# Ten slots instead of six for the first blocks of w_in, and the 32-token tile in seventh place

## The edit

The blocks 6 to 9 of w_in get slots of their own: one in the place that `w_out`'s block 0 takes later, three in the buffer V' (`vp`), which is filled later. The first ten blocks so have ten slots; blocks 10 to 15 go to the slots of blocks 0 to 5, and from 16 on six slots go round as before. GpSimd issues blocks 6 to 9 when the tile in place 8 of the input order has landed. The 32-token tile moves from place 8 to place 6 (`HALO`), so that a core's own tiles 6 and 7 come at places 7 and 8; the orders on TensorE, ScalarE and VectorE follow, and the transposes of the 32 tokens are done at i == 5. The multiplications of group 2, `ua(2, 0)`, move from i == 6 to i == 5.

```diff
@@ -108,6 +109,21 @@
 WIN_COL = ([c for j in range(8) for c in (24 + j, 16 + j)] + [c for j in range(8) for c in (j, 8 + j)]
            + list(range(32, 40)))
+
+
+def win_slot(q):
+
+    return q if q < 10 else (q - 10) % NWIN
+
+
+def win_turn(q):
+
+    return 1 if q < 10 else 2 + (q - 10) // NWIN
+
+
+def win_prev(q):
+
+    return q - 10 if q < 16 else q - NWIN
 def win_free(S, q):
@@ -209,6 +225,7 @@
         cv0 = at[0]
         at[0] += 32768
+        WIN += [place("wine%d" % i, (KT, 128), BF16, (wx0, cv0 + 15872, cv0 + 19968, cv0 + 24064)[i]) for i in range(4)]
         C = place("c", (64, 128), F32, cv0)
         VP = place("vp", (64, 132), BF16, cv0 + 15872)
         SP_ = place("sprime", (64, 256), BF16, cv0)[:, :, 0:128]
@@ -269,7 +286,8 @@
         OSD = [vcol("osq", 7 * i + 5) for i in range(8)]
         ORS = [vcol("osq", 7 * i + 6) for i in range(8)]
         d_x = [S.d_x0, S.d_x1, S.d_x2, S.d_x3]
-        d_win = [S.d_win0, S.d_win1, S.d_win2, S.d_win3, S.d_win4, S.d_win5]
+        d_win = [S.d_win0, S.d_win1, S.d_win2, S.d_win3, S.d_win4, S.d_win5, S.d_wine0, S.d_wine1, S.d_wine2,
+                 S.d_wine3]
         d_dg = [S.d_dg0, S.d_dg1]
         d_wout = [S.d_wout0, S.d_wout1, S.d_wout2, S.d_wout3]
         d_vd = [S.d_vd0, S.d_vd1, S.d_vd2]
@@ -279,17 +297,18 @@
         def x_src(i):
-            if i < 8:
-                return xo_q[i]
-            return xp_d[1008:1040, :] if i == 8 else xp_d[(i - 9) * 128:(i - 8) * 128, :]
+            if i < 9:
+                return xp_d[1008:1040, :] if i == HALO else xo_q[i - (i > HALO)]
+            return xp_d[(i - 9) * 128:(i - 8) * 128, :]
         TB = 6
         def tr_dst(i, k0):
-            if i < 8:
-                return HNT[:, k0:k0 + 8, i * 128:i * 128 + 128], 128
-            if i == 8:
+            if i == HALO:
                 return HNTP[:, k0:k0 + 8, 1008:1040], 32
+            if i < 9:
+                o = (i - (i > HALO)) * 128
+                return HNT[:, k0:k0 + 8, o:o + 128], 128
             n = 112 if i == 16 else 128
             return HNTP[:, k0:k0 + 8, (i - 9) * 128:(i - 9) * 128 + n], n
@@ -312,17 +331,18 @@
                 ins.then_inc(S.t_tr, 1)
             def win_wait(q):
-                e.wait_ge(d_win[q % NWIN], 16 * (q // NWIN + 1))
+                e.wait_ge(d_win[win_slot(q)], 16 * win_turn(q))
             def proj(q, out, rhs, k0=0, k1=KT):
                 for k in range(k0, k1):
-                    ins = e.matmul(out, lhsT=WIN[q % NWIN][:, k, :], rhs=rhs(k), start=(k == 0), stop=(k == KT - 1))
+                    ins = e.matmul(out, lhsT=WIN[win_slot(q)][:, k, :], rhs=rhs(k), start=(k == 0), stop=(k == KT - 1))
                 return ins
             def glu_part(kind, j, i, n=1):
-                e.wait_ge(S.a_tr, i + n)
-                e.wait_ge(S.v_tr, i + n)
+                last = i + n - 1
+                e.wait_ge(S.a_tr, last + 1 + (last >= HALO))
+                e.wait_ge(S.v_tr, last + 1 + (last >= HALO))
                 h, o = i // 4, 128 * (i % 4)
                 if i == 4 and j == 1:
                     e.wait_ge(S.a_ub if kind == "ub" else S.v_v, u_n(0, 0))
@@ -381,11 +401,13 @@
                 glu_part("ua", 0, i)
                 if i == 5:
                     ub(2, 0)
-                elif i == 6:
-                    ua(2, 0)
-                transposes(i + 1)
+                if i < 7:
+                    transposes(i + 1 + (i == 6))
                 glu_part("ub", 1, i)
                 glu_part("ua", 1, i)
+                if i == 5:
+                    transposes(7)
+                    ua(2, 0)
             halo(0)
             halo(1)
             T_AT = {2: (None, 9), 3: (10, 11), 4: (12, 13), 5: (14, 15), 6: (16, None), 7: (None, None)}
@@ -656,18 +678,23 @@
                 root(i)
             sigmoid_b(0, 0)
             sigmoid_b(1, 0)
-            for i in range(6, 9):
-                squares(i)
-                copy_t(i - 1)
-                root(i)
+            squares(6)
+            copy_t(5)
+            root(6)
+            squares(7)
+            copy_t(6)
+            root(7)
+            sigmoid_b(2, 0)
+            squares(8)
+            copy_t(7)
+            root(8)
             squares(9)
-            squares(10)
-            sigmoid_b(2, 0)
+            copy_t(8)
             sigmoid_b(0, 1)
-            copy_t(8)
             sigmoid_b(1, 1)
             sigmoid_h(0)
             sigmoid_h(1)
+            squares(10)
             root(9)
             root(10)
@@ -912,15 +939,15 @@
                 copy_t(i - 1)
                 scale(i)
             glu(2, 0)
+            copy_t(8)
+            prep(9)
             glu(0, 1)
-            copy_t(8)
             glu(1, 1)
             e.wait_ge(S.d_flag, 16)
             glu_h(0)
             glu_h(1)
-            prep(9)
+            scale(9)
             prep(10)
-            scale(9)
             scale(10)
             prep(11)
@@ -1180,10 +1207,10 @@
         @block.gpsimd
         def _(e):
             def load_win(q):
-                if q >= NWIN:
-                    sem, v = win_free(S, q - NWIN)
+                if q >= 10:
+                    sem, v = win_free(S, win_prev(q))
                     e.wait_ge(sem, v)
-                e.dma_start(out=WIN[q % NWIN], in_=win_d[WIN_COL[q]]).then_inc(d_win[q % NWIN], 16)
+                e.dma_start(out=WIN[win_slot(q)], in_=win_d[WIN_COL[q]]).then_inc(d_win[win_slot(q)], 16)
             def load_wout(cc):
                 e.dma_start(out=WOUT[cc], in_=wout_d[cc * 128:(cc + 1) * 128, :]).then_inc(d_wout[cc // 4], 16)
@@ -1208,20 +1235,19 @@
             for q in range(2, NWIN):
                 e.wait_ge(d_win[q - 2], 16)
                 load_win(q)
-            for q in range(NWIN, 9):
+            e.wait_ge(S.d_x0, 48)
+            for q in range(NWIN, 10):
                 load_win(q)
             e.dma_start(out=wga, in_=wga_d).then_inc(S.d_wga, 16)
             e.dma_start(out=wgx, in_=wgx_d).then_inc(S.d_wgx, 16)
             e.dma_start(out=dg4, in_=dg4_d).then_inc(S.d_dg4, 16)
-            for q in range(9, 19):
+            for q in range(10, 22):
+                if q == 19:
+                    e.wait_ge(S.v_hb, 17)
+                    e.wait_ge(S.a_sq, 17)
+                    taps(0)
+                    taps(1)
                 load_win(q)
-            e.wait_ge(S.v_hb, 17)
-            e.wait_ge(S.a_sq, 17)
-            taps(0)
-            taps(1)
-            load_win(19)
-            load_win(20)
-            load_win(21)
             for j in range(8):
                 if j > 0:
                     cast_xc(True, j - 1, 0)
@@ -1269,7 +1295,7 @@
                 if i >= 4:
                     e.wait_ge(S.a_sq, i - 3)
                     e.wait_ge(S.v_hb, i - 3)
-                if 2 <= i < 8:
+                if 2 <= i < 9:
                     e.wait_ge(d_x[(i - 2) % 4], 16 * ((i - 2) // 4 + 1))
                 e.dma_start(out=XS[i % 4][0:rows(i), :], in_=x_src(i)).then_inc(d_x[i % 4], 16)
```

More of the change, by code:

```diff
@@ L26 @@
 NT = 17
+HALO = 6
 SEMS = (
-    "v_on t_t1 t_t2 v_t1 v_t2 v_one d_vd2 v_xo d_dg4 d_wout0 d_wout1 d_wout2 d_wout3 d_dg0 d_dg1 t_np v_np v_row d_x0 d_x1 d_x2 d_x3 d_vecs d_flag d_npre d_wga d_wgx "
+    "d_wine0 d_wine1 d_wine2 d_wine3 v_on t_t1 t_t2 v_t1 v_t2 v_one d_vd2 v_xo d_dg4 d_wout0 d_wout1 d_wout2 d_wout3 d_dg0 d_dg1 t_np v_np v_row d_x0 d_x1 d_x2 d_x3 d_vecs d_flag d_npre d_wga d_wgx "
     "d_win0 d_win1 d_win2 d_win3 d_win4 d_win5 d_pw d_npost d_xe0 d_xe1 d_out0 d_out1 "
@@ L248, in build_program @@
         WHOME = ([wx0, cb0, dg40, dg40 + 4096, wg0]
-                 + [win0 + (win_q("gc", m) % NWIN) * 4096 for m in range(2, 7)] + [cv0 + m * 4096 for m in range(6)])
+                 + [win0 + win_slot(win_q("gc", m)) * 4096 for m in range(2, 7)] + [cv0 + m * 4096 for m in range(6)])
         XE = [place("xe%d" % i, (D,), F32, hnt0 + i * 16384) for i in range(2)]
@@ L261, in rows @@
         def rows(i):
-            return 32 if i == 8 else 128
+            return 32 if i == HALO else 128
         SQ = [vecs[0:rows(i), VC["ssq"] + 3 * i:VC["ssq"] + 3 * i + 1] for i in range(NT)]
```

## What the kernel has to compute

```python
h = concatenate([meta, x], axis=1)                  # (4, 2064, 2048) float32
hn = rms_norm(h, pre_norm_w)
z = hn @ w_in + b_in                                # w_in: 2048 x 5120, here 40 blocks of 128 columns
# columns of z: x_lru | g_lru | u_conf (value, gate) | g_conf, the parts 1024 wide (u_conf 2048)
xc = causal_depthwise_conv(x_lru, lru_conv_w, lru_conv_b)            # width 4
y_lru = rg_lru(xc, ...) * silu(g_lru)                                # linear recurrence over tokens
v = u_conf[:, :, :1024] * sigmoid(u_conf[:, :, 1024:])
v = silu(layer_norm(causal_depthwise_conv(v, dw_w, dw_b)))           # width 31, V' in the kernel
y_conf = (v @ pw_w + pw_b) * silu(g_conf)
y = concatenate([y_lru, y_conf], axis=-1) @ w_out
h = h + rms_norm(y, post_norm_w)
```

## Where the time went without the edit

| | before |
|---|---|
| time, median of 3 runs | 633.14 us (632.57 to 633.25) |
| the profiled execution's own time | 633.56 us |
| its span on the slowest core (core 4) | 632.0 us |
| spans of the 8 cores | 626.2 to 632.0 us |
| PE busy | 584.8 us (93%) |
| VectorE (DVE), ScalarE (ACT), GpSimd (POOL) busy | 319.0, 302.2, 85.6 us |
| mean granted TensorE clock, cores 0 to 7 | 0.988 0.989 0.989 0.983 0.986 0.988 0.988 0.983 |
| HBM read | 115.82 MB |

### One profiled run, no edit

The page is one execution under the profiler, slowest core; times in us unless marked ns, Lnnn a source line. Parts: engine busy times, 40 slices in busy tenths (PEclk is TensorE's granted clock), DMA queues, the critical chain, the costliest instruction groups (busy, mean ns, idle before and its releaser), DMA issues.

```text
span 632.0 us, 10993 instructions; the slowest of 8 cores (626.2 to 632.0 us)
## 1 busy us (share of the span) xinstructions
PE 584.8 (93%) x3871; PEld 322.8 (51%) x3928; DVE 319.0 (50%) x467; ACT 302.2 (48%) x466; POOL 85.6 (14%) x129
## 2 busy tenths in 40 slices
PE   4689798499999999999999999999999999999995
PEld 2677644155555655555555555554555444444442
DVE  4356473251122465757483839397725724343453
ACT  3257576152113666666757484845996003212121
POOL 1100110000101131413131313162120000000000
PEclk9999999699999999999999999999999999999998
DMA  7996399977499544455353535149999501533342
GB/s 183 247 252 212 134 191 233 217 135 115 76 187 171 89 75 77 75 109 90 63 101 57 105 61 104 30 81 169 165 172 176 201 1 55 212 133 134 133 172 95
DMA packets 30406, 83.56 MB, mean 132 GB/s; under 512 B 11249, under 2 KB 11377, under 8 KB 26993
## 3 DMA queue, kind: packets, MB, share of 16 engines
q0 software_dynamic: 11952, 43.52, 40.6%
q1 hardware_dynamic: 18402, 39.34, 20.0%
HBM read 115.82 MB, written 10.55 MB: 200 GB/s over the span
## 4 chain that ended last, share of the span: by engine, by line
PE 66%; DMA 13%; DVE 8%; ACT 7%; issue 5%; DVEq 0%; POOL 0%; SPq 0%; ACTq 0%; POOLq 0%
PE ps L319 33%; PE ps L591 17%; DMA xs<-xo 7%; DMA win<-w_in_r 6%; PE ps L582 4%; PE ps L471 3%; DVE ip L1011 3%; PE ps L444 2%; ACT L738 1%; DVE ip L1006 1%; DVE xmp L991 1%; ACT xmp L738 1%; PE ps L310 1%; ACT rp L733 1%; PE ps L480 1%
## 5 line engine op out<-in xcount | busy, mean ns | idle before, releaser
L319 PE MATMUL ps<-hnt,win 128*128 128x512 bf16 (+2 forms) x1579 | 291.3, 339 | 20.3 <-DMA win<-w_in_r 12.8
L319 PEld LDWEIGHTS ps<-hnt,win 128*128 128x128 bf16 x1616 | 141.6, 100 | 146.8 <-issue 24.6
L821 ACT ACTIVATE jk<-ps 128x512 bf16<-128x512 f32 x32 | 19.1, 596 | 108.9 <-PE ps L591 108.7
L319 PE MATMUL ps<-hntp,win 128*128 128x32 bf16 (+2 forms) x640 | 67.8, 257 | 2.8 <-DVE hntp L869 2.4
L591 PE MATMUL ps<-wout,yl 128*128 128x512 bf16 x251 | 59.6, 379 | 0.3
L591 PE MATMUL ps<-wout,yc 128*128 128x512 bf16 x250 | 59.5, 379 | 0.3
L319 PEld LDWEIGHTS ps<-hntp,win 128*128 128x128 bf16 x640 | 44.5, 97 | 23.0 <-issue 3.0
L1186 POOL DMA_DIRECT2D win<-w_in_r x40 | 21.4, 536 | 224.1 <-PE ps L319 192.1
L1154 DVE TENSOR_TENSOR outt<-ps,npost 128x512 f32<-128x512 f32 x32 | 22.0, 690 | 44.8 <-ACT jk L821 44.7
L621 ACT ACTIVATE jk<-xs 128x2048 bf16<-128x2048 f32 (+1 forms) x17 | 32.4, 1905 | 22.8 <-DMA xs<-xo 15.2
L863 DVE SCALAR_TENSOR_TENSOR hnb<-xs,vecs,npre 128x2048 bf16<-128x2048 f32 (+1 forms) x17 | 40.0, 2351 | 1.8
(11 more groups left out here) (120 smaller groups left out, 665.6 us busy)
## 6 DMA issues: line engine op xcount, KB each, us to landing
win<-w_in_r POOLq DMA_DIRECT2D x40, 512.0 KB, 7.9
dg<-taps POOLq DMA_DIRECT2D x16, 640.0 KB, 7.8
xs<-xo SPq DMA_DIRECT2D x8, 1024.0 KB, 11.8
xs<-xp SPq DMA_DIRECT2D x8, 1024.0 KB, 10.7
wout<-w_out POOLq DMA_DIRECT2D x16, 512.0 KB, 14.8
xe<-xo SPq DMA_DIRECT2D x8, 1024.0 KB, 5.4
out<-outt SPq DMA_DIRECT2D x32, 256.0 KB, 2.3
vd<-v SPq DMA_DIRECT2D x8, 264.0 KB, 10.4
```

Source lines behind the costliest of these rows:

```text
L319: ins = e.matmul(out, lhsT=WIN[q % NWIN][:, k, :], rhs=rhs(k), start=(k == 0), stop=(k == KT - 1))
L821: e.activation(out=JK2, in_=PSB[(i % 2) * 4 + dsl], func=AF.Square, accum_out=OSQ[i][:, dsl:dsl + 1]).then_inc(S.a_osq, 1)
```

## On the chip

New time over old: 0.9884, so faster.

| | before | after |
|---|---|---|
| time, median of 4 runs each | 633.19 us (632.57 to 634.22) | 626.07 us (625.85 to 626.60) |
| ratio | | 0.9884, 95% interval 0.9871 to 0.9897 |
| time of the profiled execution | 633.56 us | 625.91 us |
| spans of the 8 cores, mean | 626.2 to 632.0 us, 628.9 | 618.7 to 624.4 us, 621.9 |
| slowest core | 4 | 1 |

What follows compares the result with a forecast made beforehand. The prediction took TensorE to bound this stretch, but for two gaps; 10.9 + 1.6 + 3.2 + 1.5 = 17.2 us, less 2 us for small waits, gave 618 us, with 8 chances in 10 between 614.5 and 624.

Steps and rivals of the forecast that it cites:

- The main cause: Ahead of the matmuls at 119.32, TensorE's 10.90 us wait for block 9 of w_in goes, its load starting earlier.
- the 17 of the forecast: Loads of blocks 6 to 9 start some 17 us earlier, about when place 8 lands, while DMA engines are little used.
- What returns as small waits, 2 us: 2 us taken off the gain: 7 MB of weights share queues with tiles 9 to 12; next blocks are wanted sooner.
- The rival named in the prediction: Early backlog delays tiles 9 and 10; TensorE waits about 20 us in pieces, clock falls, near 636 us; slower: 0.03.
- The gap of 2.36 us and 0.8 for the transposes goes: Ahead of the halo's matmuls, 2.36 us plus about 0.8 for its transposes go, the 32 tokens being long ready.
- All on the chain: The whole sum of 17.2 us of removed waits and slow clock was claimed to lie on the chain.
- The clock terms: Faster clock saves 1.6 us on 32 matmuls behind block 9's gap and 1.5 us on 31 after the halo's gap.
- What follows only moves forward: Work after this stretch is bound by TensorE and should only move forward in time; no size change claimed.

## Afterwards

### Why the prediction was half right

**The main cause was right.** The kernel gains because TensorE no longer waits for block 9 of w_in: that wait was 10.90 us on the slowest core and 6.4 to 10.9 us on the others, 8.4 on average, and it is gone on all. The ten slots alone, with the old order of the tiles, gave 626.55 us where the kernel before took 635.0 (ratio 0.9855); the new order of the tiles alone gave 634.77 (0.9994). Both together gave ratios of 0.9884 and 0.9895 in two measurements, so the new order added nothing that the runs show. The DMA share from 60 to 80 us rose from 0.38 to 1.03, as argued: the loads went into unused time. They were issued 22.5 us earlier (54.79 against 77.28 us on the slowest cores), not the 17 of the forecast.

**The size was wrong: 15.2 us forecast, 7.1 measured** (7.6 between the slowest cores of the two profiles). The forecast added up 17.2 us of waits and slow clock that would go, and took off 2 us for small waits that would come back. By parts of the slowest core's path (stage 2 begins at the first matmul of 348 columns):

| part | forecast | measured | miss |
|---|---|---|---|
| opening, to the transposes at place 5 | 0 | +1.3 | 1.3 |
| from there to the 32-token matmuls | -3.2 | -0.8 | 2.4 |
| from there to stage 2 | -10.9 - 1.6 - 1.5 = -14.0 | -9.4 | 4.6 |
| stage 2 and after | 0 | +1.3 | 1.3 |
| allowance for small waits | +2.0 | | -2.0 |
| sum | -15.2 | -7.6 | 7.6 |

*"What returns as small waits, 2 us" was the term that was mis-sized most: 7.0 us came back, 4.6 around tile 11 and 2.4 at places 7 and 8.* Behind the wait for block 9 another was hidden. ScalarE could start on tile 13 at 22.0 us after the start of the 32-token matmuls before the change (slowest core) and at 25.1 us after it: the load was issued 1 us later by that measure and took 2 us longer (16.8 against 14.7 us; on the mean of the 8 cores 16.2 against 13.8), with DMA engines that now have been full since 60 us. The Trainium skill (DMA: Bandwidth & Descriptors, "Queues, rings and completion order") says that each DMA engine goes round-robin between the queues that have work for it; by that rule the tiles of x share the engines with the weights from 55 us on in the changed kernel and only from 77 us on before, and the longer landing agrees with it. Whether tile 13 loses the time itself or the tiles ahead of it in SyncE's queue lose it was not separated.

ScalarE works in order and has that tile's squares ahead of the copy of tile 10, on which TensorE's next transposes wait: 3.14 us, and 1.3 us of slower clock behind it (16 transposes 1.67 us instead of 1.06, the 32 tokens 1.06 instead of 0.96, 48 matmuls 11.15 instead of 10.52). That these squares are the cause is shown: with them behind the copy, the wait is gone on all cores. On seven of them some of it comes back at tile 13 (0.25 to 2.95 us), so the landing itself is late.

That the blocks up to 11 and the 3 MB of gate and convolution weights are issued early is what makes it later: with the new order of the tiles and the old six slots, where GpSimd issues them from 75 to 80 us on, tile 13 takes 13.2 us on average instead of 16.2, and tile 11 is waited for on three cores only, by 0.5 to 1.3 us. The blocks behind those are not: with blocks 12 and later held back until tile 13 had landed, it still took 16.6 us. The rival named in the prediction, tiles 9 and 10 landing late and blocking the copies behind their squares for about 20 us, was this mechanism, three tiles too early and four times too large: tiles 9 and 10 were not late enough to be waited for.

*"The gap of 2.36 us and 0.8 for the transposes goes" counted a removal and no replacement.* With the 32 tokens in place 6, only 1.96 us of matmuls stand between their transposes and those of the next tile, while ScalarE and VectorE need 3.7 us for copy, root and scaling in a row, as their queues had it. TensorE waits 1.76 us there and 0.48 us one tile on, where this chain is longer (5.7 us, 1.28 of them the load of ScalarE's function table) and so is the cover. With root and scaling put ahead of the copies, and the sigmoid that forced the table load behind them, both waits vanish, the part shrinks by 2.1 us, and the kernel takes 624.0 us (0.9825). The prediction read which tile would be ready early, but not how far apart the tiles would then stand on the other engines.

*"All on the chain" took the slowest core's wait for the kernel's.* Core 4 was the slowest before because it had the longest wait for block 9, 10.90 us where the average was 8.4. With that wait gone, another core sets the time, in part by how late its first loads came: core 1 was at the transposes of place 5 at 51.4 us, 1.6 us after the average. It had been among the fastest (626.4 us) and gained 2.0 us only, while core 0 gained 11.5; which cores come late differs from one execution to the next, so the gain of a single core says little. The mean over the cores fell by 6.9 us.

*The clock terms were right.* Behind the 32 tokens, 32 matmuls take 7.07 us on the slowest core, so the 1.5 us are there. The 32 matmuls of block 9 now stand in the row of 48 that took 11.15 us; at full clock it would be 10.52, so their 1.6 us came too, and the lower clock behind the new wait took 1.3 back. With the squares of tile 13 moved behind the copy, the one core without any such wait took 90.9 us from the 32-token matmuls to stage 2, and the forecast's terms give 104.6 - 14.0 = 90.6.

*"What follows only moves forward" was off by 1.2 us.* Stage 2 runs to within 0.1 us as before for seven of its eight rounds and loses 1.2 us in the last, with one wait for GpSimd's cast (timeline of PE after, core 1):

```profile
...
406.52 0.31 PE L476 MATMUL ps<-xcbp,wga 128*128 128x348 bf16 x1 [1.49 <-POOL xcbp L1221]
...
```

It is absent in the kernel before, with the order alone and with blocks 12 and later held back (305.5 to 305.7 us for this part), and there, on all eight cores, in the changed kernel, with the slots alone and with the squares or the roots moved (306.3 to 306.6). The reason was not found.

### What to carry to other kernels

A long wait hides the ones behind it: before taking its length as the gain, list for each engine the next transfers and the in-order neighbours they block, and ask when those would be needed once everything comes sooner. Moving a small tile forward shortens the cover of the tile after it, so check the chain of copy, root and scaling against the work that is left between two transposes. And with eight cores, take the gain from the mean over the cores, not from the slowest one, if the wait that goes is what made it the slowest.

### What the runs showed of the hardware

The input comes at another time on each core, and on other cores in each execution. The transposes at place 5 start between 47.6 and 51.4 us before the change, with cores 2 and 5 first and 7 last, and between 47.3 and 51.9 after it, with 0 and 7 first and 6 last; in the later runs up to 53.7. This scatter of some 4 us stands beside a gain of 7.

The same load takes longer where another queue has been full for longer. ScalarE could start on tile 13 (1 MB, issued by SyncE) 13.2 us after its issue (mean of 8 cores) where blocks 6 to 9 and the 3 MB of GpSimd's queue were issued from 75 to 80 us on, by core, and 16.2 us after it where they were issued from 50 to 56 us on, with the same tiles ahead of it in SyncE's queue.

The same gap does not always cost clock. After the wait of 2.49 us at the 32 tokens the next 31 recorded matmuls took 6.85 us on core 2 and the next 32 took 8.75 us on core 0, in the same execution of the kernel before; at full clock 32 take 7.07.
